# Two order changes in a state-space stage: a ScalarE exponential and a VectorE accumulation

## What was changed

On ScalarE, the exponential of the decays, which fills `tok[:, 3]` for `from_state`, moves from ahead of the copies of the turned x to behind the four z gates of the first half. On VectorE, `values(0)` moves ahead of `from_state(0, 1)`. Nothing else differs.

```diff
             w.beside(U["z1"] + 4, [conv_x(2, m) for m in range(4)])
             silu_x(11)
-            act.wait_ge(tok_ready, 2)
-            act.activation(tok[:, 3, :, :], tok[:, 1, :, :], ACT.Exp).then_inc(etok, 1)
 
             def tokens_x(m):
...
                 tokens_x(m)
             for t in range(T):
                 silu_z(0, t)()
+            act.wait_ge(tok_ready, 2)
+            act.activation(tok[:, 3, :, :], tok[:, 1, :, :], ACT.Exp).then_inc(etok, 1)
             w.upto(U["z1"] + 8)
             act.wait_ge(xbc_ready, 12)
             decay(0)
...
             state(0, 2)
             weigh(1)
             score(4)
+            values(0)
             from_state(0, 1)
-            values(0)
             score(5)
             w.upto(U["q0"] + 2)
```

## What the kernel has to compute

```python
def ssd_mixer(xbc_raw, z, dt_raw, ...):
    xbc = silu(causal_depthwise_conv(xbc_raw, conv_w, conv_b))
    xs, bm, cm = split(xbc)
    dt = softplus(dt_raw + dt_bias)
    a_cs = cumsum(dt * a)                      # within chunks of 128 tokens
    xdt = xs * dt
    decay = exp(where(tri, a_cs_l - a_cs_s, -inf))
    y_diag = ((cm @ bm.T) * decay) @ xdt       # "values" of 16 heads
    chunk_states = bm.T @ (xdt * exp(a_cs_end - a_cs))
    ...                                        # states_in: scan over the 4 chunks
    y_off = (cm @ states_in) * exp(a_cs)       # "from_state"
    y = y_diag + y_off + d_skip * xs
    yg = y * silu(z)                           # then a group RMS norm
```

## The kernel as it stood

| | |
|---|---|
| median of 3 runs | 1599.53 us (1599.07 to 1600.67) |
| profiled execution, its own time | 1598.81 us |
| its span in the profile | 1596.6 us |
| TensorE busy | 1526.9 us (96%) |
| VectorE busy | 805.9 us (50%) |
| ScalarE busy | 616.0 us (39%) |
| chain that ended last | PE 88%, DVE 7%, ACT 3% |
| state-space stage around the change | about 87 to 195 us of the span |
| the moved exponential itself (L1862) | 0.31 us, from 105.57 us |
| table loads around it on ScalarE | 1.28 us each, at 104.28 (L1862), 117.22 (L1832) and 124.08 us (L1887) |

### One profiled run, no edit

One profiled execution on the slowest core, in us unless ns is written; L12 is line 12 of the kernel. 1 busy time (PEld: TensorE's weight loads), 2 busy tenths in 40 slices (PEclk: granted clock), 3 DMA queues, 4 the chain that ended last, 5 costly groups with the idle time before them and its releaser, 6 DMA issues.

```text
span 1596.6 us, 20967 instructions
## 1 busy us (share of the span) xinstructions
PE 1526.9 (96%) x7452; PEld 1107.6 (69%) x7452; DVE 805.9 (50%) x1465; ACT 616.0 (39%) x1174; POOL 142.3 (9%) x160
## 2 busy tenths in 40 slices
PE   7999999989999999999999999999997999999958
PEld 6777788845887888888887888877884333333337
DVE  4957765687235566655324346763645222222256
ACT  5656543477224545553224323554336000000033
POOL 1014200010000000000000002000010122222110
PEclk9999999999999999999999999999997999999979
DMA  5433243210332333333333322321363999999441
GB/s 206 128 85 98 81 116 96 79 60 28 93 93 86 99 99 93 98 99 94 98 99 93 99 67 92 94 79 54 97 233 125 414 410 400 385 385 380 173 177 53
DMA packets 93408, 232.93 MB, mean 146 GB/s; under 512 B 15632, under 2 KB 15888, under 8 KB 89104
## 3 DMA queue, kind: packets, MB, share of 16 engines
q1 hardware_dynamic: 79872, 209.75, 38.7%
q0 software_dynamic: 13168, 21.87, 4.2%
q10 hardware_dynamic: 288, 0.23, 0.0%
HBM read 282.05 MB, written 16.84 MB: 187 GB/s over the span
## 4 chain that ended last, share of the span: by engine, by line
PE 88%; DVE 7%; ACT 3%; issue 1%; DMA 1%; POOL 0%; SPq 0%; DVEq 0%; ACTq 0%; POOLq 0%
PE ps L350 21%; PE ps L352 21%; PE ps L351 21%; PE ps L1035 11%; PE ps L1054 5%; PE ps L1017 1%; DVE acc L2073 1%; ACT Pb L1962 1%; PE ps L459 1%; DVE lo L345 1%; PE ps L1738 1%; PE ps L1596 1%; PE ps L1726 1%; PE ps L1712 1%; DVE Pb L2315 1%
## 5 line engine op out<-in xcount | busy, mean ns | idle before, releaser
L345 DVE TENSOR_TENSOR lo<-raw,hi 128x512 fp32r<-128x512 f32 x288 | 198.4, 711 | 296.1 <-ACT hi L335 295.9
L335 ACT ACTIVATE hi<-raw 128x512 fp32r<-128x512 f32 x288 | 176.6, 632 | 389.1 <-PE ps L352 388.7
L350 PE MATMUL ps<-HTh,lo 128*128 128x512 f32 x688 | 269.9, 392 | 5.7 <-DVE HTl L423 3.6
L352 PE MATMUL ps<-HTh,hi 128*128 128x512 f32 x688 | 267.9, 389 | 0.0
L351 PE MATMUL ps<-HTl,hi 128*128 128x512 f32 x688 | 267.8, 389 | 0.0
L350 PEld LDWEIGHTS ps<-HTh,lo 128*128 128x128 f32 x688 | 129.1, 188 | 35.5 <-issue 3.6
L352 PEld LDWEIGHTS ps<-HTh,hi 128*128 128x128 f32 x688 | 129.2, 188 | 27.3
L351 PEld LDWEIGHTS ps<-HTl,hi 128*128 128x128 f32 x688 | 129.2, 188 | 26.1
L350 PE MATMUL ps<-hi,HTl 128*128 128x512 f32 (+1 forms) x352 | 138.7, 394 | 0.5 <-ACT zs L1832 0.4
L352 PE MATMUL ps<-hi,HTh 128*128 128x512 f32 (+1 forms) x352 | 134.9, 383 | 0.0
L351 PE MATMUL ps<-lo,HTh 128*128 128x512 f32 (+1 forms) x352 | 134.9, 383 | 0.0
(11 more groups left out here) (388 smaller groups left out, 2490.3 us busy)
## 6 DMA issues: line engine op xcount, KB each, us to landing
raw<-in_wstream SPq DMA_DIRECT2D x384, 256.0 KB, 2.7
slot<-in_wexp SPq DMA_DIRECT2D x64, 1024.0 KB, 14.4
slot<-in_wexp SPq DMA_DIRECT2D x16, 2048.0 KB, 15.3
cum<-cum_d POOLq DMA_DIRECT2D x16, 256.0 KB, 3.7
fcb<-fc_d POOLq DMA_DIRECT2D x16, 256.0 KB, 3.6
YG<-ye_d SPq DMA_DIRECT2D x4, 1024.0 KB, 8.6
X<-in_x SPq DMA_DIRECT2D x4, 512.0 KB, 5.7
xg_d<-xn POOLq DMA_DIRECT2D x4, 512.0 KB, 4.2
```

Source lines behind the costliest of these rows:

```text
L335: act.activation(hi[:, i % RING, :], raw[:, i % RING, :], ACT.Copy).then_inc(hi_ready, 1)
L345: dve.tensor_tensor(lo[:, i % RING, :], raw[:, i % RING, :], hi[:, i % RING, :].bitcast(F32), ALU.subtract).then_inc(lo_ready, 1)
L350: pe.matmul(o, al, bh, start=start, stop=False)
L352: return pe.matmul(o, ah, bh, start=False, stop=stop)
```

## Timing with the edit

About level: a run takes 0.2% less time than it did.

| | before | after |
|---|---|---|
| median | 1599.26 us (1598.16 to 1600.67, 10 runs) | 1596.30 us (1594.73 to 1597.63, 10 runs) |
| profiled execution, its own time | 1598.81 us | 1596.42 us |
| its span | 1596.6 us | 1594.2 us |

The ratio is 0.998, with a 95% interval of 0.9971 to 0.9988: the kernel became 2.96 us faster, and the interval reaches from 1.9 to 4.6 us. This is clear of no change, but the bound of 0.2% lies in the middle of the interval.

What follows compares the result with a forecast made beforehand. The prediction took TensorE to set the pace, nearly always busy but standing still twice. Its terms, 1.6 + 1.7 + 0.3 + 0.6 = 4.2 us faster, gave 1595.3 us, range 1592.5 to 1598.3.

Steps and rivals of the forecast that it cites:

- The length of the wait: At the first copy of the turned x, TensorE's wait of 2.11 us falls to about 0.5 us, worth 1.6 us.
- The clock behind that wait: Behind the wait for the turned x, the granted clock of 0.57 over 4 us becomes full, giving back 1.7 us.
- The earlier value products: At the first value products, the first head starts 1.8 us earlier, the second only 0.3 us, worth 0.3 us.
- The half clock behind the value products: Half clock from 145 to 148 us costs 1.5 us; chance 0.4 that it goes, counted as 0.6 us.
- The late decays and masks: Behind the z gates, decays come 0.3 us later and VectorE's mask product 1.6 us later; nothing counted for either.

## Looking back

### Why the forecast of 1595.3 us held, and which of its terms did not

**The cause.** The kernel became 3.0 us faster (ratio 0.998, 0.9971 to 0.9988) because TensorE no longer waits for ScalarE's exponential. ScalarE used to load a table (1.28 us) and compute the exponential (0.31 us) just before it copied the turned x out of PSUM, and TensorE stood still for 2.11 us until the first copy. Behind the z gates the same work costs nothing, and the wait is 0.49 us. With only the exponential moved the kernel took 1596.06 us; with only the value products moved, 1599.17 us, ratio 0.9999 to before. With the whole change and three plain copies put where the exponential had been, 1599.25 us, as slow as before.

**The length of the wait, 1.6 us: right.** The wait fell from 2.11 to 0.49 us, by 1.62 us, and the load and the exponential that had stood there take 1.28 + 0.31 = 1.59 us. The kernel with only the value products moved had, in its profile, the same clock at both places as the whole change (full at the first, half at the second). From the last Silu to the transposes of y at the end of the stage it took 90.4 us, and with the whole change 88.7 us, so the wait alone is worth 1.6 to 1.7 us at the end of the stage. The Trainium skill (ScalarE: Activation LUTs, What ACT_TABLE_LOAD costs) gives 1283 ns for a table load, and the trace agrees with 1.28 us. The 1380 ns of drain that this section of the Trainium skill counts on top of each switch don't appear here: the load started 0.02 us after the Silu ahead of it had ended, and the exponential 0.01 us after the load.

**The clock behind that wait, 1.7 us: the mechanism was right, the size was that of one execution.** The forecast took the clock of 0.57 in the one profile as a fixed part of the kernel, but it differs between like waits, and what decides it is not shown. Eight waits of 1.9 us put into an even stream of matmuls were followed by a half clock three times and by a full clock five times, in one execution; each half clock cost 1.6 us. At the old place itself the clock fell in the profile before and in that with the three copies, and stayed full in that with only the value products moved, whose wait was 2.12 us. So a wait of about 2 us lowered the clock in 5 of 11 cases, and the term is, as an estimate from these counts, 5/11 x 1.6 = 0.7 us on average; the three profiles of the old place alone would give 2/3 x 1.6 = 1.1 us. That a short wait by itself keeps the clock was right: behind eight waits of 0.85 us it never fell, nor behind the wait of 0.49 us in the five profiles that have it.

**The earlier value products, 0.3 us: about 0.1 us of it is the order.** The traces before and after differ by 0.35 us at the second place, but before the change the half clock began within these products and 16 of them took 2.22 us; at full clock, with only the exponential moved, they took 1.97 us, and against that kernel the whole change was 0.11 us ahead. The times of the launches can't show so little: the kernel with this part alone is between 1.6 us faster and 1.3 us slower than before. The forecast saw why the gain is small: the second head waits for a score that VectorE finishes no earlier, so one wait of 2.54 us became two of 0.75 and 1.43 us. It did not count that the products take longer in two pieces, 1.07 + 1.10 us.

**The half clock behind the value products, 0.6 us as 1.5 us at a chance of 0.4: not gained.** In the profile after the change it is still there, with 1.7 us. In all five profiles with the two waits (0.74 or 0.75 us, then 1.43 to 1.83 us) the clock was half behind them; behind the one wait of 2.54 or 2.55 us it was half in the profile before and full in that with only the exponential moved. So nothing here shows that splitting the wait helps the clock. With the next score moved ahead as well, one wait of 0.75 us was left there and the clock behind it was full in the profile, yet the median fell only to 1595.15 us, 1.15 us below the whole change.

**The late decays and masks: right to count nothing.** One table load now serves the exponential and the decays, and TensorE was busy with the z1 stream meanwhile; from the start of that stream to the product ahead of the first value products it took 18.17 us before (121.28 to 139.45) and after (119.12 to 137.29).

**The sum.** With these sizes it is 1.6 + 0.7 + 0.1 = 2.4 us, and the median fell by 3.0 us; the interval of 1.9 to 4.6 us holds this sum as well as the forecast's 4.2. The clock's share can also be read from the runs as a whole: the mean granted clock of a launch was 0.9860 before (34 runs) and 0.9868 after (10 runs), and 0.0008 of 1597 us is 1.3 us at full effect for both places together, where the forecast counted 1.7 + 0.6 = 2.3 us. This is an estimate, from clocks listed to three places, and a rough one. So the forecast time came close, but its two clock terms together were probably too large, and the spread of the launches hides the difference: that much of the hit is luck. The forecast gave 0.64 to a gain of over 0.2%; the measured 0.19%, with an interval to both sides, does not decide that. The whole gain stayed to the end, as foretold, since TensorE is busy nearly throughout: its start of the transposes after the stage and the end of the span moved by 2.3 and 2.4 us.

### What to carry to other kernels

Look for what the feeding engine does between two dependent steps of the busiest one: a function from another table there costs its table load at full length, and grouping functions by table (here three loads became one) moves it to where it is hidden. Count the length of a wait as a cost in every launch, and a low clock seen behind it in one profile as a chance, to be weighed by how often like waits are followed by it (here 5 of 11). Before an instruction is moved ahead for a consumer, look at what the consumer needs next: here the second head needed a score behind the same work, and 1.8 us of head start shrank to between 0.1 and 0.35 us.

### What the hardware showed that was not expected

- The granted clock behind a wait differs between equal waits: 0.57 behind three and 1.00 behind five of eight waits of 1.86 to 1.91 us, in the same stream of the same execution. Behind eight waits of 0.82 to 0.87 us it was 1.00 each time. Behind two waits close together, of 0.74 or 0.75 us and of 1.43 to 1.83 us, it was low in all five profiles that have them (0.57 over 4 us).
- The first 32 transposes of the kernel took from 5.10 to 6.37 us in the profiles of kernels whose program is the same up to there, with single ones at 272 to 448 ns. The rows read a granted clock of 1.00 there in each of them, so they don't show what made the slow ones slow. The Trainium skill (TensorE: Matmul & The Clock Gate, Part 1: The HAM clock gate) says that one kernel began with 6, 11 or 14 slow matmuls in different runs. The traces agree in that the slow start varies, here by 1.3 us.
- A low clock does not cost time everywhere. In the profile after the change it was 0.66 from 320 to 325 us, where TensorE once waited 1.34 us for VectorE, and 1.00 in the one before. Yet TensorE was as far ahead behind it as in front of it: the transposes of y began 2.3 us earlier than before the change (193.4 against 195.7 us), and so did the products of L1738 in the attention part (332.5 against 334.8 us).
- A wait costs TensorE more than the idle time in the trace: 0.85 us of idle time lengthened the stream by 1.1 us, and 1.9 us by 2.1 us.
